# A limit of two weight transfers under way in a hybrid decoder layer

**Profile.** The page is one execution under the profiler, slowest core; times in us unless marked ns, Lnnn a source line. Parts: engine busy times, 40 slices in busy tenths (PEclk is TensorE's granted clock), DMA queues, the critical chain, the costliest instruction groups (busy, mean ns, idle before and its releaser), DMA issues.

```text
span 432.6 us, 12862 instructions; the slowest of 8 cores (427.5 to 432.6 us)
## 1 busy us (share of the span) xinstructions
PE 402.9 (93%) x5646; PEld 369.8 (85%) x5646; DVE 258.7 (60%) x489; ACT 138.7 (32%) x247; POOL 148.2 (34%) x219
## 2 busy tenths in 40 slices
PE   3899998899998899999999889999999999999996
PEld 2689988799998799999999678899989899877773
DVE  4977699867655846365664877599931124424422
ACT  3856623554343323132331388511120010000000
POOL 5164333222306989889885910000000000000000
PEclk9999999999999999999999999999999999999989
DMA  7971171616183144365263830499389999999910
GB/s 205 322 246 51 51 250 67 229 43 243 59 229 79 53 192 173 123 244 177 71 242 125 202 129 3 135 336 320 138 260 326 326 334 336 324 328 337 344 66 24
DMA packets 32516, 83.74 MB, mean 194 GB/s; under 512 B 12445, under 2 KB 12445, under 8 KB 32461
## 3 DMA queue, kind: packets, MB, share of 16 engines
q1 hardware_dynamic: 25952, 79.83, 55.0%
q10 hardware_dynamic: 5965, 1.23, 1.5%
q0 software_dynamic: 544, 1.87, 1.4%
HBM read 81.56 MB, written 1.36 MB: 192 GB/s over the span
## 4 chain that ended last, share of the span: by engine, by line
PE 48%; POOL 21%; DVE 13%; DMA 7%; issue 6%; ACT 4%; SPq 1%; POOLq 0%; ACTq 0%; DVEq 0%
PE ps L1163 13%; POOL fox_o L523 8%; PE ps L1105 6%; PE ps L719 5%; PE ps L1176 5%; POOL v_c L527 4%; POOL work L527 4%; POOL w_lo L654 4%; DVE conv_out L1691 3%; DMA x_in<-in_x_t 3%; PE ps L1031 2%; PE ps L1058 2%; DMA sel_raw<-in_selects 2%; PE ps L1071 2%; PE ps L1042 2%
## 5 line engine op out<-in xcount | busy, mean ns | idle before, releaser
L719 PE MATMUL ps<-h_hi,w_hi 128*128 128x268 f32 (+1 forms) x384 | 83.2, 298 | 5.4 <-DVE h_lo L1541 2.7
L719 PE MATMUL ps<-h_lo,w_hi 128*128 128x268 f32 (+1 forms) x384 | 79.2, 288 | 0.0
L719 PE MATMUL ps<-h_hi,w_lo 128*128 128x268 f32 (+1 forms) x384 | 79.1, 288 | 0.0
L654 POOL TENSOR_TENSOR w_lo<-ring,w_hi 128x256 fp32r<-128x256 f32 x68 | 52.7, 806 | 64.1 <-ACT w_hi L1206 61.0
L719 PEld LDWEIGHTS ps<-h_hi,w_hi 128*128 128x128 f32 x384 | 60.5, 191 | 9.1 <-issue 5.4
L719 PEld LDWEIGHTS ps<-h_hi,w_lo 128*128 128x128 f32 x384 | 60.5, 191 | 0.0
L719 PEld LDWEIGHTS ps<-h_lo,w_hi 128*128 128x128 f32 x384 | 60.5, 190 | 0.0
L1691 DVE SCALAR_TENSOR_TENSOR conv_out<-ps,prm,conv_out 128x528 f32<-128x528 f32 x48 | 36.8, 767 | 10.8 <-ACT conv_out L1282 9.6
L798 PE MATMUL ps<-h_own,ring 128*64 128x66 f32 (+1 forms) x1152 | 36.6, 223 | 0.0
L798 PEld LDWEIGHTS ps<-h_own,ring 128*64 128x64 f32 x1152 | 34.9, 137 | 1.6
L1206 ACT CAST w_hi<-ring 128x1024 fp32r<-128x1024 f32 x24 | 25.0, 1042 | 33.6 <-PE ps L719 24.7
(11 more groups left out here) (310 smaller groups left out, 745.9 us busy)
## 6 DMA issues: line engine op xcount, KB each, us to landing
ring<-in_w_units SPq DMA_DIRECT2D x76, 512.0 KB, 7.1
late<-in_w_units SPq DMA_DIRECT2D x16, 1024.0 KB, 22.6
merge_mem<-in_w_units SPq DMA_DIRECT2D x6, 1024.0 KB, 22.6
score_mem<-in_w_units SPq DMA_DIRECT2D x4, 1024.0 KB, 15.6
m_mem<-in_w_units SPq DMA_DIRECT2D x4, 1024.0 KB, 19.7
v_mem<-in_w_units SPq DMA_DIRECT2D x2, 1536.0 KB, 23.7
x_in<-in_x_t SPq DMA_DIRECT2D x4, 528.0 KB, 10.7
key_mem<-in_w_units SPq DMA_DIRECT2D x2, 1024.0 KB, 17.8
```

Of the source, the lines that this page charges most:

```text
L654: nc.gpsimd.tensor_tensor(w_lo[:, u % 2, at], ring[:, slot, at], w_hi[:, u % 2, at].bitcast(F32), ALU.subtract).then_inc(sem("w_lo"), 1)
L719: mm = nc.tensor.matmul(out[:, half, :], a(s, k), x[:, k, HALO - halo + half * HL:HALO + (half + 1) * HL], start=start and n == 0, stop=st ...
```

**Timings so far.**

- time, median of 2 runs: 434.99 us (434.64 to 435.33)
- time of the profiled execution: 434.53 us
- its span, slowest core (all: 427.5 to 432.6): 432.6 us
- TensorE matmuls busy: 402.9 us (93%)
- VectorE / ScalarE / GpSimd busy: 258.7 / 138.7 / 148.2 us
- share of TensorE in the chain that ended last: 48%
- share of DMA in that chain: 7%
- moved by DMA over the span: 83.74 MB
- bytes from 255 to 433 us: 42.59 MB

**Computes.**

```python
h = rmsnorm(h_res, norm1_g[l])
proj = h @ w_in[l]
...
y_a = fox_attention(fq, fk, fv, log_f).reshape(B_, L, FOX_W) @ w_branch_a[l]
...
y_b = o_b.reshape(B_, L, GDN_W) @ w_branch_b[l]
gates = jax.nn.sigmoid(gate_logit).reshape(B_, L, N_BRANCH, D)
mixed = gates[:, :, 0] * y_a + gates[:, :, 1] * y_b
h_res = h_res + mixed @ w_out[l]
h = rmsnorm(h_res, norm2_g[l])
up = causal_dwconv(h @ w_up[l], ffn_conv_w[l])
u_gate, u_val = jnp.split(up, 2, axis=-1)
h_res = h_res + (jax.nn.silu(u_gate) * u_val) @ w_down[l]
```

**Modification.** From transfer number 62 on, before a transfer `n` is issued, SyncE waits until transfer `n - 2` has landed. The waits for the place to be free stay as they were, and the order of transfers too. The first 62 transfers are issued as before.

```diff
 LOADS = unit_loads()
+FIRST_POST_LOAD, UNDER_WAY = len(UNITS) - len(POST), 2
...
                 if place == LATE_PLACE[2] and not LAST_THERE[n]:

                     sp.wait_ge(sem("o_raw"), 2)
+                if n >= UNDER_WAY + FIRST_POST_LOAD:
+
+                    place_before, units_before = LOADS[n - UNDER_WAY]
+                    sp.wait_ge(sem(f"w_loaded{place_before}"), 16 * NTH_LOAD[units_before[0]])
                 if n:
                     load_units(n, at)
                 at += len(units)
```

**Predicted.** TensorE was taken to bound the end, with DMA also full but some 15 us ahead; 10 us of lost transfer time fits that slack, so +0 to +1 us gives 435.5 us, range 432.5 to 445.

**After the run.** New time over old: 1.0052, so slower.

| | before | with the limit |
|---|---|---|
| median, all runs (us) | 434.73 (13 runs) | 437.03 (14 runs) |
| ratio to before | 1 | 1.0052, 95% interval 1.0031 to 1.0072 |
| profiled execution (us) | 434.53 | 436.15 |
| its span, slowest core (all cores) | 432.6 (427.5 to 432.6) | 433.4 (428.0 to 433.4) |

The kernel is slower by half a per cent, 2.3 us by the medians (437.03 - 434.73). Executions in which the cores of one die ran over 1% longer at a lower granted clock are left out of every ratio in this document; one of the kernel before (474.55 us) is left out so, but stands in its median. In the two profiled executions the slowest span grew by 0.8 us only.

A forecast was written before the change was run, and what follows sets the result against it.

The forecast's parts named there:

- TensorE sets the end, with 15 us of slack: From 313 us on, TensorE is full; transfers are over at about 413 us, the last unit used from about 427.8.
- a large transfer loses 0.25 us and a small one 1.0 us: Behind 313 us: loss per transfer with two under way, about 25 of 1 MB and 10 of 512 KB, 16 us at most.
- a dead time of 3.6 us: Gap from one transfer's last byte to the next but one's first: 2.5 us to start, about 1 to be seen.
- six of the 16 us lost come back: Part of the 16 us returns, since a core alone moves faster (385 GB/s at 411 us), so 10 is counted.
- the term of 10: Net lateness of the transfers from 313 us to the end, counted as 10 us against 15 of slack.
- TensorE never waits: At the end, 10 us of lateness is less than 15 of slack, so TensorE loses no time to transfers.
- the sum of 0 to 1 us: Forecast change of the whole kernel's time: +0 to +1 us.
- The way to slower: Uneven engines make each start 1 us dearer: 18 us on top of 10, 448 us; slower by over 2% 0.19.
- A rival, the granted clock: Follow-up theory, not in the prediction: slower because the clock stands at 0.81 for longer at the end; no chance given.

**Why the prediction was right, and where a step of it failed.**

The forecast was 435.5 us, within 432.5 to 445 and most likely within 2%; measured were 437.03 us and a ratio of 1.0052. The main cause of the half per cent: with two transfers under way the weight stream from 313 us on ran slower (286 GB/s in place of 332 between 352 and 400 us), and its last transfer landed 13.7 us later (428.4 us in place of 414.7). This ate the whole lead of 13.1 us that the transfers had over their use, so that TensorE on the cores that end last waited for the last single units (matmuls idle for 1.1 to 2.1 us, weight loads for up to 4.4).

Three runs side by side on one chip show it. With three under way the stream is at full rate, nobody waits, and the ratio to before is 0.9969; with two it is 1.0019; with two, and the last four transfers one by one, it is 1.0186. Against each other, two is slower than three by 1.0054 (12 executions each, medians 439.3 and 436.5 us, 95% interval 1.0036 to 1.0072 by resampling). The last landing goes with it: 416.8, 428.4 and 433.3 us as means over the cores. The size of the effect against before is less sure: 1.0052 (1.0031 to 1.0072) first, and 1.0019 (0.9993 to 1.0044) in this second set.

- **That TensorE sets the end, with 15 us of slack: held, with a slack of 13.1 us.** The prediction counted from the last bytes, put at 413 us, to the use of the last unit at 427.8. Some bytes came up to 414, and the last transfer landed at 414.7. When lateness was added behind that, by sending the last four transfers in single file, it showed in full.
- **That a large transfer loses 0.25 us and a small one 1.0 us: near in size, by a wrong reason, so this was luck.** The issues are 3.44 and 2.44 us apart, against 3.1 and 1.6 at the full rate, so the losses are 0.3 and 0.9 us. The reason given was a dead time of 3.6 us from one transfer's last byte to the next but one's first, taken from one start on an idle queue and a shortest landing of 6.7 us. That landing had its followers beside it. With one transfer under way at a time, 1 MB took 5.0 us and 512 KB took 3.2, which leaves a dead time of 1.9 and 1.6 us, and two under way should by that sum have filled the engines for 1 MB. They did not: the share was 0.85.
- **That six of the 16 us lost come back, "so that I count 10": this step failed.** It rested on a core being faster when the others are done. From the first issue to the last landing the stretch took 115.0 us in place of 101.6, so the term of 10 measured 13.4, and some 3 came back. A margin of 5 us (15 less 10) was thus none at all (13.1 less 13.7), and so "TensorE never waits" failed with it, and the sum of 0 to 1 us measured 2.3.
- **A stretch was left out.** The wait also acts on four single units before the mixing: their issues took 8.52 us in place of 2.32 from about 242 us on. TensorE waited for none of them.
- **The way to slower (18 us more from uneven engines, 448 us) did not come.** The direction was that of the miss, though. With a limit by landings the engines that finish first have only the other transfer to work on. The traces keep the landing of each of the sixteen parts of a transfer, and the parts do land apart: from first to last it is 0.45 us with one under way, 1.3 with two, 2.0 with three and 2.1 with no limit (medians, all cores, from 316 us on). The Trainium skill, "DMA: Bandwidth & Descriptors", section "Why a DMA increments its semaphore by 16 and not by 1", says that the engines of one transfer finish independently and that only the full count means that all has landed. These traces agree. With two under way a part lands 0.9 us before the last one on average. Added to a dead time of 1.9 us that is an estimate of 2.8, still less than the 3.1 us that the other transfer covers, so uneven engines by their mean do not account for the lost 15%.
- **A rival, the granted clock.** It stood at 0.82 to 0.84 from 404 to 422 us in the changed kernel's first profile and at 0.84 to 0.94 before, so part of the first difference may be its own. It doesn't explain the difference between two and three: on the two cores whose clock was the same in both (0.968 to 0.970), the spans are 435.9 us with two and 433.8 and 433.9 with three.

What stays open: why two transfers under way leave 15% of the engines' time unused when the dead time of one is covered; why three under way came out 0.3% below before (0.9945 to 0.9994), with no trace of the kernel before taken beside it; and where the rest of the 2.3 us lies. In the two profiled executions the time grew by 1.6 us and the slowest span by 0.8, so half of that is in time that no core's span covers (1.9 us before and 2.8 with the limit), and nothing here tells what it is.

**What to carry to other kernels.**

Before a limit is put on transfers under way, find the slack between the landing of the last transfer (not its last bytes) and the use of its unit, and add up what every transfer in the stretch will lose: here 35 small losses made the last landing 13.7 us later, and 13.1 us of slack hid nearly all of it. Do not discount such a sum for what "comes back" without a row that shows it. A full DMA share before the change is no proof that the time hangs on it, and a change that costs only 0.5% can have used up all the slack: the next microseconds cost in full.

**What the hardware showed that was not expected.**

- How much is under way sets the rate of 1 MB transfers: 178 GB/s from 352 to 400 us with one, 286 with two, 325 with three, 332 with no limit. The four are of the slowest core each time, from three sets of runs; with two, in the same set as three, it was 276.
- A transfer is as late as the last of its sixteen parts. One of 1.5 MB alone took 8.8 us, against 5.0 for 1 MB and 3.2 for 512 KB; fifteen of its parts had landed after 7.2 us and the last came 1.6 us behind them. The other transfer of its size in that run took 7.5 us, so 8.8 is no rule.
- The first bytes after a pause of the queue came 2.2 us after the issue (313.07 to 315.3 us, before), and 1.0 us after it when transfers followed each other one by one (448.82 to 449.8 us, one under way).
- The same stretch of the same work, 404 to 422 us, had a granted clock of 0.82 to 0.94 of full speed in one set of runs and 1.00 on nearly all cores in another. The Trainium skill, "TensorE: Matmul & The Clock Gate", section "Seeing it yourself", tells of a limit of peak current that takes a die to 13/16 of the clock when three of its cores run dense matmuls; the 0.81 that stretches here show is that level. When it comes is not as simple here: with all eight cores at their matmuls the clock was 1.00 from 340 to 400 us in the changed kernel.
